# Moving a semaphore credit from ahead of the operand preparation to behind it, in three GEMM helpers

## Chip, cores and metric

The kernel runs on one core of one Trainium2 chip. The metric is the device time in microseconds (us), lower is better. TensorE (PE) does the matrix products; VectorE (DVE), ScalarE (ACT) and GpSimd (POOL) do elementwise work; SyncE (SP) issues transfers. Each engine has an instruction stream of its own, and the streams meet only through semaphores.

## The reference

Two transformer-like blocks run one after the other on 1024 tokens of width 1024, all in float32. The first block has two layers, each with 256 further context tokens (1280 in all in its first layer). What matters here is where a large product follows a cheap elementwise step:

```python
# first block, each of two layers
y = jnp.concatenate([a_out * silu(ag), b_out * silu(bg), n_out * silu(ng)], axis=-1) @ w_out[l]
x = x + gate[:, None] * y
# second block
x = x + merged @ w_out[i]
h2 = rmsnorm(x, g_ffn[i])
u = causal_dwconv(h2 @ w_up[i], conv_w[i], conv_b[i])
x = x + (jax.nn.gelu(u[..., :D_FF], approximate=True) * u[..., D_FF:]) @ w_down[i]
ple_gate = jax.nn.sigmoid(rmsnorm(x, g_ple[i]) @ w_ple_gate[i])
x = x + ple_gate * (p[i] @ w_ple_up[i])
```

## The kernel before

Every float32 operand of a product is held as two tiles, a rounded high part and the rest (`hi`, `lo`), and each product is three matmuls: hi·hi (L265), hi·lo (L266), lo·hi (L267). A product computes 128 output features at a time (one "weight tile") for all tokens, in chunks of 512 columns (`MAIN` is two of them, `BOTH` adds one of 256), over `nk` tiles of the contraction, mostly 8.

The weight tiles come in pairs, b = 0 and 1, each with its half of the accumulator `acc`. For the first pair, SP loads the raw weights (L198 to L200) and either `part_first` on DVE splits them (L220 rounds, L222 subtracts; three pieces: two halves of tile 0, then tile 1) or, in stages with a "maker", `first_weights_high` on ACT (L230) and `first_weights_low` on POOL (L238) do. Later pairs are split by POOL in `part_weights` (L252, L254), which waits until the products that used the buffer are done (`acc_ready`).

A maker prepares the activations of the product tile by tile, k = 0 to 7, while the product may already run. There are two kinds. `Gated` (stages A and B below) multiplies each tile by a gate on DVE (L1797); ACT rounds it to `hi` (L1783), DVE makes the `lo` of even tiles (L1800) and POOL of odd ones (L1790). `Norm` (stages C and D) scales each tile by gain and reciprocal root mean square on DVE (L500), rounds on ACT (L482), and makes `lo` on DVE (L503) and POOL (L488). In these stages `multiply` puts the contraction index k outermost for the first pair, and waits ahead of each k until that one tile is ready:

```python
pe.sem_inc(acc_ready, 2)
if maker:
    maker.tensor(pe)
    pe.wait_ge(w.parted, 4)
    pe.wait_ge(acc_free, 2)
    for k in range(nk):
        maker.ready(pe, k)
```

Without a maker, PE waits for the first half of weight tile 0 and `acc_free` of 1, and does tile 0 and then tile 1 whole.

`acc_free` is the credit that says how many accumulator halves are free. It rises by one whenever DVE or ACT has drained a half, and it is given 2 at the start by the engine that drains: DVE in `gemm_residual` (L395), ACT in `gemm_gated_residual` (L1927) and in `feed_forward_up` (L2988, there named `raw_ready`). These three lines are the ones that the change moves. `gemm_store` (L342) and `gemm_merge` are not touched; `gemm_merge` gives its credit behind `part_first` already (L1999).

The stages that the three functions run, in the order of time, are named here for what follows:

- A: `gemm_residual` with `Gated`, `w_out` of layer 0, 1280 columns
- B: the same for layer 1, 1024 columns
- E: `gemm_residual` without a maker, `w_out_2`
- C: `feed_forward_up` with `Norm`, first part of `w_up_2` (its two later parts have no maker)
- F, G, H: `gemm_residual` without a maker, three parts of `w_down_2`; H has 6 tiles of the contraction instead of 8
- D: `gemm_gated_residual` with `Norm`, the last stage

Each stage ends with a barrier of all engines.

Of the kernel before, what the change touches and what calls it, by code (L numbers as in the profile page):

```python
# [208 lines left out]
def in_turn(w_of):  # L209
    return lambda i, b: w_of(2 * i + b)  # L210
# [97 lines left out]
def flat(ap):  # L308
    return ap.rearrange("p a n -> p (a n)")
# [40 lines left out]
def gemm_residual(pg, cn, w_of, n, rhs, x, parts, nk, store=None, squares=None, maker_in=None):  # L350

    nc = pg.nc
    chunks = BOTH if len(parts) == 2 else MAIN
    width = sum(cn for c0, cn, scale in parts)
    with ExitStack() as st:
        w = Weights(pg, st, nk)
        maker = maker_in(st) if maker_in else None  # L360
        acc_ready, acc_free, stored = pg.sem("acc_ready"), pg.sem("acc_free"), pg.sem("stored")
        sq_ready, sq_added = pg.sem("squares_ready"), pg.sem("squares_added")
        mean_ready, rms_ready, inverted = pg.sem("mean_ready"), pg.sem("rms_ready"), pg.sem("inverted")
        if squares:
            total, ring = squares[0], squares[1:]
        with nc.Block() as block:
            @block.sync
            def _(sp):
                stream_weights(sp, in_turn(w_of), w, 2 if maker else n)
                if maker:  # L370
                    maker.sync(sp)
                    with sp.Fori(1, n // 2) as i:
                        for b in range(2):
                            sp.wait_ge(w.parted, 2 * i + b + 1)
                            sp.dma_start(w.raw[:, b], in_turn(w_of)(i, b)).then_inc(w.loaded[b], 16)

            @block.tensor
            def _(pe):
                multiply(nc, pe, w, rhs, pg.acc, chunks, nk, acc_ready, acc_free, n, maker=maker)
                if squares:  # L380
                    pe.wait_ge(sq_added, n - 1)
                    for t in range(width // P):
                        mm = nc.tensor.matmul(pg.aux[:, 0, t:t + 1], total[:, t * P:(t + 1) * P], cn["mean"][:, 0:1], start=True, stop=True)
                    mm.then_inc(mean_ready, 1)

            @block.gpsimd
            def _(pool):
                if maker:
                    first_weights_low(nc, pool, w)
                    maker.gpsimd(pool)  # L390
                part_weights(nc, pool, w, acc_ready, n)

            @block.vector
            def _(dve):
                dve.sem_inc(acc_free, 2)  # L395
                if maker:
                    maker.vector(dve)
                    maker.operands(dve)
                else:
                    part_first(nc, dve, w)  # L400

                def add_squares(t):
                    dve.wait_ge(sq_ready, t + 1)
                    if t >= 2:
                        dve.wait_ge(sq_added, t - 1)
                    nc.vector.tensor_tensor(total, total, ring[t % 2], ALU.add).then_inc(sq_added, 1)

                for t in range(n):
                    dve.wait_ge(acc_ready, t + 3)
                    for c0, cn, scale in parts:  # L410
                        tile = x[:, t, c0:c0 + cn]
                        up = nc.vector.scalar_tensor_tensor(tile, pg.acc[:, t % 2, c0:c0 + cn], 1.0 if scale is None else scale(t), tile,
                                                            ALU.mult, ALU.add)
                    up.then_inc(acc_free, 1)
                    if squares and t >= 2:
                        add_squares(t - 1)
                if squares:
                    add_squares(n - 1)
                    dve.wait_ge(rms_ready, 1)
                    nc.vector.reciprocal(pg.rstd[:, 0:width // P], pg.rstd[:, 0:width // P]).then_inc(inverted, 1)  # L420
                    dve.wait_ge(inverted, 1)

            @block.scalar
            def _(act):
                if maker:
                    first_weights_high(nc, act, w)
                    maker.scalar(act)
                for t in range(n if store is not None or squares else 0):
                    act.wait_ge(acc_free, t + 3)
                    if store is not None:  # L430
                        act.dma_start(store[:, t, :], x[:, t, 0:SEQ]).then_inc(stored, 16)
                    if squares:
                        if t >= 3:
                            act.wait_ge(sq_added, t - 2)
                        nc.scalar.activation(ring[t % 2] if t else total, x[:, t, 0:width], ACT.Square).then_inc(sq_ready, 1)
                if squares:
                    act.wait_ge(mean_ready, 1)
                    nc.scalar.activation(pg.rstd[:, 0:width // P], pg.aux[:, 0, 0:width // P], ACT.Sqrt, bias=cn["eps"][:]).then_inc(rms_ready, 1)
                if store is not None:
                    act.wait_ge(stored, 16 * n)  # L440
# [1457 lines left out]
def gemm_gated_residual(pg, w_of, n, rhs, y, x, store, maker_in):  # L1898

    nc = pg.nc  # L1900
    with ExitStack() as st:
        w = Weights(pg, st, KD)
        gate = pg.sbuf(st, "gate", [P, 2, SEQ])
        rstd_all = pg.sbuf(st, "rstd", [P, SEQ])
        maker = maker_in([gate[:, 0], gate[:, 1]], rstd_all[:])
        acc_ready, acc_free = pg.sem("acc_ready"), pg.sem("acc_free")
        gated, added, stored = pg.sem("gated"), pg.sem("added"), pg.sem("stored")
        with nc.Block() as block:
            @block.sync
            def _(sp):  # L1910
                stream_weights(sp, in_turn(w_of), w, n)

            @block.tensor
            def _(pe):
                multiply(nc, pe, w, rhs, pg.acc, MAIN, KD, acc_ready, acc_free, n, maker=maker)

            @block.gpsimd
            def _(pool):
                first_weights_low(nc, pool, w)
                maker.gpsimd(pool)  # L1920
                part_weights(nc, pool, w, acc_ready, n)

                pool.wait_ge(stored, 16 * n)

            @block.scalar
            def _(act):
                act.sem_inc(acc_free, 2)  # L1927
                first_weights_high(nc, act, w)
                maker.scalar(act)
                with act.Fori(0, n // 2) as i:  # L1930
                    for b in range(2):
                        act.wait_ge(acc_ready, 2 * i + b + 3)

                        act.wait_ge(added, 2 * i + b + 1)
                        nc.scalar.activation(gate[:, b], pg.acc[:, b, 0:SEQ], ACT.Sigmoid).then_inc(acc_free, 1)  # L1935
                        act.wait_ge(added, 2 * i + b + 3)
                        act.dma_start(flat(store[:, bass.ds(2 * i + b, 1), :]), flat(x[:, bass.ds(2 * i + b, 1), :])).then_inc(stored, 16)

            @block.vector
            def _(dve):  # L1940
                maker.vector(dve)
                dve.sem_inc(added, 2)
                with dve.Fori(0, n // 2) as i:
                    for b in range(2):
                        t = 2 * i + b
                        dve.wait_ge(acc_free, t + 3)
                        nc.vector.tensor_tensor(gate[:, b], gate[:, b], flat(y[:, bass.ds(t, 1), :]), ALU.mult).then_inc(gated, 1)  # L1947
                        dve.wait_ge(gated, t + 1)
                        tile = flat(x[:, bass.ds(t, 1), :])
                        nc.vector.tensor_tensor(tile, tile, gate[:, b], ALU.add).then_inc(added, 1)  # L1950
# [1005 lines left out]
def feed_forward_up(pg, h, conv, conv_b, t0, n, g, maker_in=None):  # L2956
# [5 lines left out]
    with ExitStack() as st:  # L2962
# [4 lines left out]
        acc_ready, raw_ready, raw_used = pg.sem("acc_ready"), pg.sem("raw_ready"), pg.sem("raw_used")  # L2967
        cleared, conv_done, gelu_done = pg.sem("cleared"), pg.sem("conv_done"), pg.sem("gelu_done")
        gated, rounded, g_parted = pg.sem("gated"), pg.sem("rounded"), pg.sem("g_parted")
        with nc.Block() as block:  # L2970
# [14 lines left out]

            @block.scalar
            def _(act):
                act.sem_inc(raw_ready, 2)  # L2988
                if maker:
                    first_weights_high(nc, act, w)  # L2990
                    maker.scalar(act)
                with act.Fori(0, n) as i:
                    for b in range(2):
                        act.wait_ge(acc_ready, 2 * i + b + 3)
# [221 lines left out]
```

## Time and profile before

| | us |
|---|---|
| median of 3 runs | 4318.18 |
| the three runs | 4309.67, 4318.26, 4318.18 |
| the profiled execution: its time | 4309.67 |
| the profiled execution: span of its instructions | 4307.8 |
| PE busy in that span | 3677.5 (85%) |
| DVE, ACT, POOL busy | 2014.7, 1146.2, 1527.3 |
| mean granted TensorE clock, as a share of 2.4 GHz | 0.923 |

A row of the timeline has the start in us from the beginning of the span, the duration in us, the engine, the source line, the operation, the tiles it writes and reads with shapes, and in brackets the idle time ahead of it and what ended it. "x2" says that two instructions were merged into one row. DVEq and ACTq are the sequencers of DVE and ACT: instructions there are semaphore and register work, which the engine's datapath does not see.

### The profile page before, as it was taken

How to read it: one execution, taken by the hardware profiler on the slowest of the kernel's cores; microseconds unless marked ns; L12 is line 12 of the kernel's file. 1: busy time of each engine (PE TensorE's matmuls, PEld its weight loads, DVE VectorE, ACT ScalarE, POOL GpSimd, SP SyncE). 2: the span in 40 equal slices, each digit the busy share in tenths (PEclk: the TensorE clock that was granted, in tenths of full speed). 3: DMA queues.
4: the chain of work that ended last, by engine and by line, in shares of the span. 5: the costliest groups of instructions: out<-in, count | busy, mean ns of one | idle time of the engine just before them, and what ended most of it. 6: DMA issues, size and time to landing. Idle time of an engine off the chain costs nothing. (4 is left out here: it accounts for less than half of the span.)

```text
span 4307.8 us, 58653 instructions
## 1 busy us (share of the span) xinstructions
PE 3677.5 (85%) x24448; PEld 2699.0 (63%) x24448; DVE 2014.7 (47%) x2027; ACT 1146.2 (27%) x1570; POOL 1527.3 (35%) x803
## 2 busy tenths in 40 slices
PE   5999798697799798587999997866878889989878
PEld 1788333176678533366777776743467777877766
DVE  2443566463443465653449404454552651643525
ACT  1214344042213344131235312224410320110112
POOL 1232266014233266023336534413432422422223
PEclk8999799798899899798999999887989899999989
DMA  5011000404111000122211220010041111111111
GB/s 197 30 35 67 8 1 2 148 2 155 55 40 57 27 1 1 33 98 85 73 69 49 86 91 4 4 69 0 1 148 47 49 39 49 49 39 45 38 44 68
DMA packets 93885, 226.43 MB, mean 53 GB/s; under 512 B 28496, under 2 KB 38096, under 8 KB 92640
## 3 DMA queue, kind: packets, MB, share of 16 engines
q1 hardware_dynamic: 83584, 189.62, 13.1%
q10 hardware_dynamic: 10080, 33.61, 2.1%
q8 instruction: 169, 2.77, 0.3%
q14 instruction: 52, 0.43, 0.0%
HBM read 184.37 MB, written 38.83 MB: 52 GB/s over the span
## 5 line engine op out<-in xcount | busy, mean ns | idle before, releaser
L265 PE MATMUL acc<-h_hi,weights_hi 128*128 128x512 f32 (+1 forms) x1152 | 452.9, 393 | 85.8 <-DVE h_lo L1800 41.1
L266 PE MATMUL acc<-h_lo,weights_hi 128*128 128x512 f32 (+1 forms) x1152 | 450.5, 391 | 0.0
L252 POOL TENSOR_TENSOR weights_hi<-weights,ones 128x1024 fp32r<-128x1024 f32 (+3 forms) x100 | 175.2, 1752 | 774.9 <-PE acc L267 774.9
L267 PE MATMUL acc<-h_hi,weights_lo 128*128 128x512 f32 (+1 forms) x1152 | 449.4, 390 | 0.0
L1540 PE MATMUL acc<-h_hi,weights_hi 128*128 128x512 f32 (+1 forms) x928 | 366.9, 395 | 24.2 <-DVE h_lo L1716 18.2
L1542 PE MATMUL acc<-h_hi,weights_lo 128*128 128x512 f32 (+1 forms) x928 | 340.5, 367 | 0.0
L1541 PE MATMUL acc<-h_lo,weights_hi 128*128 128x512 f32 (+1 forms) x928 | 340.0, 366 | 0.0
L945 DVE TENSOR_REDUCE part_max<-aux 128x2 f32<-128x856 f32 (+5 forms) x234 | 237.8, 1016 | 207.9 <-PE aux L811 142.1
L265 PEld LDWEIGHTS acc<-h_hi,weights_hi 128*128 128x128 f32 x1152 | 222.3, 193 | 134.1 <-issue 66.3
L2166 PE MATMUL acc<-h_hi,weights_hi 128*128 128x512 f32 x672 | 274.4, 408 | 25.1 <-DVE h_lo L2444 15.1
L1576 POOL TENSOR_TENSOR weights_hi<-weights,ones 128x1024 fp32r<-128x1024 f32 x44 | 85.7, 1947 | 518.9 <-PE acc L1542 406.6
L1730 DVE RECIPROCAL arena<-arena 128x512 f32<-128x512 f32 (+1 forms) x48 | 141.8, 2953 | 264.7 <-ACT arena L1686 264.7
L2168 PE MATMUL acc<-h_hi,weights_lo 128*128 128x512 f32 x672 | 263.6, 392 | 0.0
L2167 PE MATMUL acc<-h_lo,weights_hi 128*128 128x512 f32 x672 | 263.4, 392 | 0.0
L267 PEld LDWEIGHTS acc<-h_hi,weights_lo 128*128 128x128 f32 x1152 | 222.0, 193 | 44.9
L266 PEld LDWEIGHTS acc<-h_lo,weights_hi 128*128 128x128 f32 x1152 | 222.5, 193 | 43.9
L254 POOL TENSOR_TENSOR weights_lo<-weights,weights_hi 128x1024 fp32r<-128x1024 f32 (+3 forms) x100 | 239.6, 2396 | 7.8
L926 ACT ACTIVATE probs<-acc 128x1024 f32<-128x1024 f32 (+1 forms) x168 | 168.7, 1004 | 256.6 <-PE acc L844 234.0
L855 PE MATMUL acc<-probs,v_tok 128*64 128x512 f32 (+3 forms) x864 | 221.4, 593 | 2.3 <-DVE inverse L965 2.3
L1540 PEld LDWEIGHTS acc<-h_hi,weights_hi 128*128 128x128 f32 x928 | 176.7, 190 | 66.6 <-issue 31.5
L811 PE MATMUL aux<-k_twice,q_both_parts 64*128 64x428 f32 (+5 forms) x468 | 115.6, 490 | 112.5 <-DVE part_max L945 39.0
L1541 PEld LDWEIGHTS acc<-h_lo,weights_hi 128*128 128x128 f32 x928 | 177.0, 191 | 40.7 <-issue 13.4
(409 smaller groups left out, 7624.4 us busy)
## 6 DMA issues: line engine op xcount, KB each, us to landing
weights<-in_w_in SPq DMA_DIRECT2D x44, 512.0 KB, 3.5
weights<-in_w_up SPq DMA_DIRECT2D x41, 512.0 KB, 3.4
weights<-in_w_mod SPq DMA_DIRECT2D x6, 2048.0 KB, 7.9
weights<-in_w_mod ACTq DMA_DIRECT2D x6, 2048.0 KB, 7.9
weights<-in_w_out SPq DMA_DIRECT2D x21, 512.0 KB, 3.5
arena<-in_x SPq DMA_DIRECT2D x2, 4096.0 KB, 21.0
mixer_gates<-arena SPq DMA_DIRECT2D x32, 256.0 KB, 2.0
x_between<-arena ACTq DMA_DIRECT2D x16, 512.0 KB, 2.6
```

The lines of the kernel that those rows point to most:

```text
L254: nc.gpsimd.tensor_tensor(w.lo[:, b], w.raw[:, b], full(w.hi[:, b]), ALU.subtract).then_inc(w.parted, 1)
L265: nc.tensor.matmul(out, w.hi[:, b, k, :], hi[:, kr, cols], start=(k == 0), stop=False)
L266: nc.tensor.matmul(out, w.hi[:, b, k, :], lo[:, kr, cols], start=False, stop=False)
L267: return nc.tensor.matmul(out, w.lo[:, b, k, :], hi[:, kr, cols], start=False, stop=(k == nk - 1))
L855: mm = nc.tensor.matmul(outs[blk % 2][halves[hh], skip:qn], pairs[p].v(t, hh), probs[:, e % ring, hh, skip:qn], start=i == 0, stop=e == bl ...
L945: nc.vector.tensor_reduce(part_max[:, b % 2, j, :, i:i + 1], max_tile(m)[:, :, 0:cw], AX_X, ALU.max, negate=True).then_inc(max_done, 1)
L1540: nc.tensor.matmul(out, w_hi[:, b, k, :], hi[:, k, cols], start=(k == 0), stop=False)
L1541: nc.tensor.matmul(out, w_hi[:, b, k, :], lo[:, k, cols], start=False, stop=False)
L1542: return nc.tensor.matmul(out, w_lo[:, b, k, :], hi[:, k, cols], start=False, stop=(k == KD - 1))
L2166: nc.tensor.matmul(out, w_hi[:, b, k, :], hi[:, k, at], start=(k == 0), stop=False)
L2167: nc.tensor.matmul(out, w_hi[:, b, k, :], lo[:, k, at], start=False, stop=False)
L2168: return nc.tensor.matmul(out, w_lo[:, b, k, :], hi[:, k, at], start=False, stop=(k == KD - 1))
```

## The change

Three credits move down by a few lines. In `gemm_residual` DVE gives `acc_free` its 2 behind the maker's work and the wait for the maker's loads (stages A and B), or behind `part_first` (stages E to H). In `gemm_gated_residual` (D) and `feed_forward_up` ACT gives it behind the rounding of the first weights and of all eight tiles; without a maker `feed_forward_up` gives it where it did.

```diff
             @block.vector
             def _(dve):
-                dve.sem_inc(acc_free, 2)
                 if maker:
                     maker.vector(dve)
                     maker.operands(dve)
                 else:
                     part_first(nc, dve, w)
+                dve.sem_inc(acc_free, 2)
...
             @block.scalar
             def _(act):
-                act.sem_inc(acc_free, 2)
                 first_weights_high(nc, act, w)
                 maker.scalar(act)
+                act.sem_inc(acc_free, 2)
...
             @block.scalar
             def _(act):
-                act.sem_inc(raw_ready, 2)
                 if maker:
                     first_weights_high(nc, act, w)
                     maker.scalar(act)
+                act.sem_inc(raw_ready, 2)
```

## Rows read from the trace of the kernel before

**Rows 1.** Page of the profile, busy time, share and instructions of PE.

```profile
PE 3677.5 (85%) x24448; PEld 2699.0 (63%) x24448; DVE 2014.7 (47%) x2027; ACT 1146.2 (27%) x1570; POOL 1527.3 (35%) x803
```

**Rows 2.** Waits of PE, stage C: total us, times, longest.

```profile
PE acc L265 <- DVE h_lo L503: 9.1, 1, 9.1
PE acc L265 <- POOL weights_lo L254: 3.2, 1, 3.2
```

**Rows 3.** Timeline of stage A, four engines.

```profile
998.00 0.77 PE L265 MATMUL acc<-h_hi,weights_hi 128*128 128x512 f32 x1 [16.38 <-DVE h_lo L1800]
...
1019.59 5.68 DVE L1797 TENSOR_TENSOR arena<-arena 128x1280 f32<-128x1280 f32 x2
...
1021.11 1.26 ACT L1783 CAST h_hi<-arena 128x1280 fp32r<-128x1280 f32 x1 [1.54 <-DVE arena L1797]
...
1025.19 1.48 DVE L1800 TENSOR_TENSOR h_lo<-arena,h_hi 128x1280 fp32r<-128x1280 f32 x1
...
1031.33 0.40 PE L265 MATMUL acc<-h_hi,weights_hi 128*128 128x512 f32 x1
...
1034.81 0.40 PE L265 MATMUL acc<-h_hi,weights_hi 128*128 128x512 f32 x1
...
1035.06 1.90 POOL L252 TENSOR_TENSOR weights_hi<-weights,ones 128x1024 fp32r<-128x1024 f32 x1 [5.41 <-PE acc L267]
```

**Rows 4.** Timeline of stage B.

```profile
1909.76 0.76 PE L265 MATMUL acc<-h_hi,weights_hi 128*128 128x512 f32 x1 [15.20 <-DVE h_lo L1800]
...
1927.46 1.05 ACT L1783 CAST h_hi<-arena 128x1024 fp32r<-128x1024 f32 x1 [1.23 <-DVE arena L1797]
...
1938.92 1.90 POOL L252 TENSOR_TENSOR weights_hi<-weights,ones 128x1024 fp32r<-128x1024 f32 x1 [4.51 <-PE acc L267]
```

**Rows 5.** Timeline of stage C.

```profile
3357.48 0.77 PE L265 MATMUL acc<-h_hi,weights_hi 128*128 128x512 f32 x1 [9.14 <-DVE h_lo L503]
...
3369.00 4.65 DVE L500 SCALAR_TENSOR_TENSOR u<-xT,g_ffn,raw 128x1024 f32<-128x1024 f32 x2
...
3379.63 1.90 POOL L252 TENSOR_TENSOR weights_hi<-weights,ones 128x1024 fp32r<-128x1024 f32 x1 [2.42 <-PE acc L267]
...
3380.94 1.01 ACT L2996 COPY raw<-acc 128x1024 f32<-128x1024 f32 x1
```

**Rows 6.** Timeline of stage D.

```profile
4206.45 0.77 PE L265 MATMUL acc<-h_hi,weights_hi 128*128 128x512 f32 x1 [10.91 <-DVE h_lo L503]
...
4217.98 4.65 DVE L500 SCALAR_TENSOR_TENSOR gate<-xT,g_ple,rstd 128x1024 f32<-128x1024 f32 x2
...
4229.08 1.90 POOL L252 TENSOR_TENSOR weights_hi<-weights,ones 128x1024 fp32r<-128x1024 f32 x1 [2.88 <-PE acc L267]
```

**Rows 7.** Window over the first pair of stage C: busy us of each engine, granted clock, DMA.

```profile
3357.40:3380.80 23.40, 23.32 (x96) 19.00 (x96) 17.34 (x11) 7.47 (x7) 10.66 (x5) 0.93 0.00 1
```

**Rows 8.** DMA view of stage A: issues, KB each, median us to landing.

```profile
arena<-in_ctx SPq DMA_DIRECT2D x1, 1024.0 KB, 20.7
```

**Rows 9.** Sequencer instructions by line: duration ns, first and last start.

```profile
L1942 DVEq EVENT_SEMAPHORE  x1: 21/21/21, 4222.6 to 4222.6; - x1
...
L1999 DVEq EVENT_SEMAPHORE  x1: 21/21/21, 3146.6 to 3146.6; - x1
...
L2999 ACTq FUSED_REGOPS  x22: 43/43/43, 3379.7 to 4054.8; - x22
```

**Rows 10.** Timeline at the first product of `gemm_merge`, a stage not changed.

```profile
3146.78 0.76 PE L265 MATMUL acc<-y_hi,weights_hi 128*128 128x512 f32 x1 [22.78 <-DVEq L1999]
```

**Rows 11.** Timeline of stage E, then of stage H.

```profile
3245.98 0.79 PE L265 MATMUL acc<-merged_hi,weights_hi 128*128 128x512 f32 x1 [9.31 <-DVE weights_lo L222]
...
3248.51 1.23 DVE L222 TENSOR_TENSOR weights_lo<-weights,weights_hi 128x1024 fp32r<-128x1024 f32 x1
...
4078.36 0.79 PE L265 MATMUL acc<-g_hi,weights_hi 128*128 128x512 f32 x1 [12.80 <-DVE weights_lo L222]
...
4080.21 0.96 DVE L222 TENSOR_TENSOR weights_lo<-weights,weights_hi 128x768 fp32r<-128x768 f32 x1
```

## Prediction, made before the change was run

> **What bounds the kernel now.** The page of the profile comes first: PE is busy 85% of the span [rows 1], so its idle time is what can still be lost or won, and the other engines matter where PE waits for them. The waits of PE come second. In stage C, PE has two waits at `acc`: 9.1 us ahead of the first product, ended by the first `h_lo` of the maker, and 3.2 us ahead of the second pair of weight tiles [rows 2]. From there on it has none in the stage. Stages A, B and D look the same. So each of these stages is: a wait for the first prepared tile, the first pair of weight tiles at PE's speed while the maker prepares the rest, a short wait for POOL's split of the next weights, then PE alone to the end. Anything that delays the end of the first pair delays the whole stage, and the barrier behind it hands the delay on. The timeline comes third, for the moments at which the first pair starts and ends. In C the product starts at 3357.48, while DVE is still scaling the last two tiles from 3369.00 to 3373.65 [rows 5]: the reader should see that some 16 us of products lie beside the maker's work.
>
> **The change part by part.** Nothing is added or taken away but the place of one semaphore instruction of 21 ns [rows 9]. Its price is what PE may not do until it comes. Behind PE's wait for the credit are queued all matmuls of the first pair, then POOL's next split (L252 waits for `acc_ready`), the draining on DVE or ACT and the stores. The products no longer overlap the maker. The transfers don't move: SP's refetch of weights waits for `parted`, which the change does not touch, and so arrives earlier than needed.
>
> When does the credit arrive? It stands behind the maker's last instruction. `gemm_gated_residual` already has such an instruction in the trace: L1942, on DVE right behind the maker. It ran at 4222.6 [rows 9]; the last L500 ended at 4217.98 + 4.65 = 4222.63 [rows 6], and only then could the last L503 start. So it ran at the start of the instruction ahead of it, not at its end. The second witness is `gemm_merge`, which gives its credit behind the split of the weights: L1999 ran at 3146.6 [rows 9] and PE began at 3146.78, its wait put down to L1999 [rows 10]; so 0.18 us from credit to product. The third shows more: L2999 on ACT follows L2996 in the program and ran first at 3379.7 [rows 9], while the copy of L2996 started at 3380.94 [rows 5]. The sequencer had passed an instruction whose waits were met and whose engine was not free. It does not pass an unmet wait, or L1942 would stand much earlier.
>
> The Trainium skill, page "PSUM — Partial Sum Buffer", section "Engine vs sequencer instructions", says that semaphore instructions run on the sequencer, which waits only until earlier instructions are dispatched. By that rule the sum is the one below; with credits that come at completion it would be the 85 us of a rival. The trace agrees with it in all three places.
>
> I therefore take the credit at the time when the last maker instruction's own wait is met, and for the first pair these lengths. From PE's start to POOL's L252, which the first tile's end releases, C takes 3379.63 − 3357.48 = 22.15 us [rows 5] and D 4229.08 − 4206.45 = 22.63 [rows 6]; in neither does PE stop between, so I use 22.4 for an undisturbed pair of 1024 columns. About 1.6 us of it in C is the lower clock after idling: granted clock 0.93 over 23.4 us [rows 7], 0.07 × 23.4. Stage A has 1280 columns: 1034.81 − 1031.33 = 3.48 us per k at full clock [rows 3], eight of them 27.8, less half of one (the other tile's share of the last k) 1.7, plus 2.0 for the lower clock (nearest rows: C and D, which differ by 0.5) gives 28.1.
>
> - **A**: the last DVE instruction is the sixth tile's L1800. It waits for ACT's L1783, done at 1021.11 + 1.26 = 1022.37, and is then queued behind L1797, busy until 1025.27 [rows 3]. Credit 1022.37, product 1022.55, POOL released 1050.65 instead of 1035.06 [rows 3]: +15.6. The credit's other wait, for the maker's loads, is hidden: `in_ctx` lands 20.7 us after issue [rows 8], and it is issued while the first tile is gated, before PE's 998.0 [rows 3], so by 1018.7.
> - **B**: L1783 done at 1927.46 + 1.05 = 1928.51, product 1928.69, plus 22.4 is 1951.1 instead of 1938.92 [rows 4]: +12.2.
> - **C**: ACT's last rounding waits for DVE's 3373.65; product 3373.83, plus 22.4 is 3396.2 instead of 3379.63 [rows 5]: +16.6.
> - **D**: 4222.63, 4222.81, plus 22.4 is 4245.2 instead of 4229.08 [rows 6]: +16.1.
> - **E**: PE starts at 3245.98, after the first half tile; the last L222 starts at 3248.51, so 3248.69: +2.7. **H**: 4078.36 becomes 4080.39: +2.0 [rows 11]. F and G have E's shapes; I take 2.7 each. Together 10.1.
>
> The A and B terms already include a gain: there PE starts at 998.00 and 1909.76, waits for gates break the pair up, and 37.1 and 29.2 us pass before POOL is released [rows 3, 4]; in one piece it takes 28.1 and 22.4. Sum: 15.6 + 12.2 + 16.6 + 16.1 + 10.1 = 70.6, say 71 us. The profiled execution was 4309.67 us, its span 4307.8 and 1.9 around it; it would become 4381. The median of the runs shown is 4318.18, 8.5 above that execution; with the same 71 it becomes 4389, a ratio of 1.016.
>
> What the trace does not show is the credit's place in A and B. Bounds: if it waits until the queued L1800 starts, A pays 2.8 more (1025.19) and B an estimated 2.2 by its shorter tiles; if it waits for completion, A pays 4.3 more (1026.67), B about 3.4, C and D about 1.05 each (a rounding of 1024 columns [rows 4]), E to G 1.23 each and H 0.96 [rows 11], 14.5 in all. The lower clock at each start may cost 0.5 more or less per stage, 4 over eight. I take the earliest place because L2999 is the nearest row.
>
> **The rivals.**
> *Credit at completion.* 71 + 14.5 = 85 us, 4404. Against it: L1942 at 4222.6.
> *The sequencer runs past waits* (the case on the other side: not slower). If DVE and ACT queued the maker's instructions with unmet waits, the credit would come as far ahead as the queue is deep. It decides once the credit comes before the first prepared tile, at 998.0 in A or 3357.5 in C: then nothing moves and the time stays 4318. Against it: L1999 stood at 3146.6, behind six short instructions and their loads, and PE waited 22.8 us for it [rows 10]. The skill's page "Advanced Engine Details and Errata", section "Engine Queue Depths", gives 8 for these two engines; a queue of that depth filled past unmet waits would take E to H to no change, and L1942 does not look like it.
> *Slack behind the first pair.* If POOL had the next weights split in any case, the 3.2 us wait [rows 2] would shrink in A to D, at most 13 us in all: 4376. Against it: L252 is itself released by the first pair's end [rows 5], so it is late by the same amount.
> *The clock stays low.* PE now idles some 25 us longer ahead of A to D. If a whole pair then ran at 1.2 GHz instead of 2.4, its 0.93 × 23.4 = 21.8 us [rows 7] would double, less the 1.6 counted already: 20 us more each, 80 in all: 4469. Against it: `gemm_merge` started after 22.8 us of idling [rows 10] and PE's clock came back within the pair in C [rows 7]; a longer idle stretch starts from the same lower level.
>
> **How the numbers follow.** The forecast has 0.80, completion 0.08, the low clock 0.04, slack 0.05, running past waits 0.03. The predicted time is 4389. Its own terms give 71 − 4 to 71 + 5 + 4, so 4385 to 4398 from the median, 8.5 lower if the runs fall where the profiled execution did. With completion above and slack below the range is 4374 to 4408. About 0.2% is what a measurement can tell from no change, 8.6 us. Only the sequencer running past waits leaves the time within it; of its 0.03 I give 0.01 to faster, since the moved instruction also leaves DVE and ACT free a little earlier, and 0.02 to same. The other cases are all slower: 0.97.
>
> **What would show it.** PE's first product of A, B, C and D at 24.6, 18.9, 16.4 and 16.4 us later than now in its stage, and all 96 (A: 144) matmuls then without a gap. Products in E to H start 0.2 us after the last L222 starts. The wait ahead of the second pair stays near 3 us, and DVE, ACT and POOL keep their durations during the maker's work. PE's busy time is the same and its idle time longer by the sum. The prediction is wrong if credits come earlier than the maker's last wait, if A's credit stands at 1025 or later, or if the makers run at another pace with PE silent.

## The result, and the profile after

| | before | changed kernel |
|---|---|---|
| median, us | 4318.22 (4309.67 to 4327.59, 4 runs) | 4389.90 (4387.99 to 4392.88, 4 runs) |
| ratio, 95% interval | 1 | 1.0166 [1.0144, 1.0188] |
| the profiled execution: time, span | 4309.67, 4307.8 | 4394.93, 4393.1 |

The change costs 71.7 us by the medians; the interval of the ratio allows 62 to 81 us. The forecast was 4389, from +71.

The waits of PE come first, as they did before. These are the ones at L265 in the changed kernel, in total us, times and longest:

```profile
PE acc L265 <- DVEq L400: 133.5, 6, 40.2
PE acc L265 <- ACTq L1929: 27.0, 1, 27.0
PE acc L265 <- DVE weights_lo L222: 25.6, 3, 13.0
PE acc L265 <- ACTq L2991: 25.0, 1, 25.0
PE acc L265 <- DVEq L1999: 23.2, 1, 23.2
PE acc L265 <- POOL weights_lo L254: 12.3, 4, 3.2
```

In six stages the first product now waits for the credit on DVE's sequencer (L400), in C and D for the one on ACT's (L2991, L1929). Ahead of C's first product PE stood 9.1 us [rows 2], now 25.0. The wait for POOL's split of the second pair is the same as it was (at most 3.2 [rows 2]).

Now the moments. The next three fences are timelines of the changed kernel, first stage A:

```profile
991.69 0.33 SPq L198 DMA_DIRECT2D weights<-in_w_out  x1
...
1027.61 5.60 DVE L1797 TENSOR_TENSOR arena<-arena 128x1280 f32<-128x1280 f32 x2
...
1029.12 1.26 ACT L1783 CAST h_hi<-arena 128x1280 fp32r<-128x1280 f32 x1 [1.55 <-DVE arena L1797]
...
1030.55 0.76 PE L265 MATMUL acc<-h_hi,weights_hi 128*128 128x512 f32 x1 [40.21 <-DVEq L400]
...
1059.54 1.90 POOL L252 TENSOR_TENSOR weights_hi<-weights,ones 128x1024 fp32r<-128x1024 f32 x1 [22.00 <-PE acc L267]
```

ACT's rounding of tile 6, the last whose `lo` DVE makes, is done at 1029.12 + 1.26 = 1030.38, and PE begins 0.17 us later, while DVE is still gating tile 7 until 1027.61 + 5.60 = 1033.21. These rows answer to [rows 3]. Next come B (to set beside [rows 4]), C ([rows 5]) and D ([rows 6]). Of each the fence shows the first product and POOL's first split, and for B and C also the rounding on ACT that lets the credit go:

```profile
1951.79 1.04 ACT L1783 CAST h_hi<-arena 128x1024 fp32r<-128x1024 f32 x1 [1.23 <-DVE arena L1797]
...
1953.00 0.77 PE L265 MATMUL acc<-h_hi,weights_hi 128*128 128x512 f32 x1 [34.29 <-DVEq L400]
...
1975.98 1.90 POOL L252 TENSOR_TENSOR weights_hi<-weights,ones 128x1024 fp32r<-128x1024 f32 x1 [17.34 <-PE acc L267]
...
3421.24 1.05 ACT L482 CAST h_hi<-u 128x1024 fp32r<-128x1024 f32 x1
...
3421.36 0.77 PE L265 MATMUL acc<-h_hi,weights_hi 128*128 128x512 f32 x1 [25.02 <-ACTq L2991]
...
3444.03 1.90 POOL L252 TENSOR_TENSOR weights_hi<-weights,ones 128x1024 fp32r<-128x1024 f32 x1 [19.31 <-PE acc L267]
...
4291.47 0.77 PE L265 MATMUL acc<-h_hi,weights_hi 128*128 128x512 f32 x1 [26.98 <-ACTq L1929]
...
4314.31 1.90 POOL L252 TENSOR_TENSOR weights_hi<-weights,ones 128x1024 fp32r<-128x1024 f32 x1 [19.47 <-PE acc L267]
```

In C the product starts 0.12 us after ACT's last rounding starts, and 0.93 us before that rounding ends. Last, H (beside [rows 11]):

```profile
4149.54 0.96 DVE L222 TENSOR_TENSOR weights_lo<-weights,weights_hi 128x768 fp32r<-128x768 f32 x1
...
4149.72 0.77 PE L265 MATMUL acc<-g_hi,weights_hi 128*128 128x512 f32 x1 [14.98 <-DVEq L400]
...
4159.58 1.47 POOL L252 TENSOR_TENSOR weights_hi<-weights,ones 128x768 fp32r<-128x768 f32 x1 [41.82 <-PE acc L267]
```

To compare stages of two executions, each moment is taken from the stage's own start, SP's first issue at L198 (A: 982.97 before, 991.69 here). "First product" is PE's at L265, "release" is POOL's first L252, which the end of the first weight tile lets go. Changed kernel against before, in us:

| | A | B | C | D | E | F | G | H | sum |
|---|---|---|---|---|---|---|---|---|---|
| first product | +23.8 | +19.1 | +15.9 | +16.0 | +2.8 | +2.5 | +2.4 | +2.2 | |
| release | +15.8 | +12.9 | +16.4 | +16.2 | +2.7 | +3.2 | +1.5 | +0.8 | 69.6 |
| release, forecast | +15.6 | +12.2 | +16.6 | +16.1 | +2.7 | +2.7 | +2.7 | +2.0 | 70.6 |

The last product of each stage is late by the same as its release, within 0.2 us. The two profiled executions differ by 85.3 us, not 70, since two stretches that the change does not touch came out 8.7 and 8.5 us longer (the sum would be 86.8; the 1.5 less is small differences of both signs). They are the one ahead of A and the one from B's release to `gemm_merge`. First before, then the changed kernel, as windows (length, busy us of PE, of the weight load, DVE, ACT and POOL, granted clock, DMA share, GB/s):

```profile
0.00:982.90 982.90, 824.28 (x4108) 513.88 (x4108) 480.01 (x611) 305.93 (x450) 298.89 (x168) 0.92 0.16 54
...
1938.90:3139.90 1201.00, 1015.13 (x11918) 776.34 (x11916) 554.42 (x511) 370.43 (x559) 486.00 (x271) 0.92 0.14 48
```

```profile
0.00:991.60 991.60, 834.72 (x4108) 521.03 (x4108) 480.07 (x611) 305.87 (x450) 298.63 (x168) 0.91 0.16 53
...
1975.90:3185.40 1209.50, 1023.58 (x11918) 779.91 (x11917) 553.77 (x511) 370.31 (x559) 484.90 (x271) 0.91 0.14 47
```

The same products took PE 10.4 and 8.5 us longer at a lower mean clock. This comes and goes: a second profiled execution of the changed kernel reached A at 982.5, but took 1215.6 us for the second stretch. Of the eight profiled executions in which the transfers of x stand as before, the one of the kernel before had the shortest second stretch. A stage is therefore compared with itself, and a whole execution only by medians.

### The profile page after: what moved, and what is told of

Read it like the earlier page. It is cut to its first block and busy times, and to the rows that moved or that the text cites. A ratio compares the mean times of both kernels' runs of the same rounds, so it can differ in the third digit from the quotient of the medians.

```text
span 4393.1 us, 58651 instructions
## 1 busy us (share of the span) xinstructions
PE 3688.7 (84%) x24448; PEld 2704.4 (62%) x24448; DVE 2013.8 (46%) x2027; ACT 1145.6 (26%) x1570; POOL 1525.1 (35%) x803
## 3 DMA queue, kind: packets, MB, share of 16 engines
q1 hardware_dynamic: 83584, 189.62, 12.8%
## 5 line engine op out<-in xcount | busy, mean ns | idle before, releaser
L265 PE MATMUL acc<-h_hi,weights_hi 128*128 128x512 f32 (+1 forms) x1152 | 450.7, 391 | 151.4 <-DVEq L400 74.5
L252 POOL TENSOR_TENSOR weights_hi<-weights,ones 128x1024 fp32r<-128x1024 f32 (+3 forms) x100 | 175.2, 1752 | 844.7 <-PE acc L267 844.7
L1540 PE MATMUL acc<-h_hi,weights_hi 128*128 128x512 f32 (+1 forms) x928 | 367.3, 396 | 24.6 <-DVE h_lo L1716 18.7
L265 PEld LDWEIGHTS acc<-h_hi,weights_hi 128*128 128x128 f32 x1152 | 221.4, 192 | 198.7 <-issue 141.1
L1541 PEld LDWEIGHTS acc<-h_lo,weights_hi 128*128 128x128 f32 x928 | 177.1, 191 | 40.7 <-issue 13.4
## 6 DMA issues: line engine op xcount, KB each, us to landing
arena<-in_x SPq DMA_DIRECT2D x2, 4096.0 KB, 20.6
```

Source lines behind the costliest of these rows:

```text
L265: nc.tensor.matmul(out, w.hi[:, b, k, :], hi[:, kr, cols], start=(k == 0), stop=False)
L1540: nc.tensor.matmul(out, w_hi[:, b, k, :], hi[:, k, cols], start=(k == 0), stop=False)
L1541: nc.tensor.matmul(out, w_hi[:, b, k, :], lo[:, k, cols], start=False, stop=False)
```

## The experiments

Each run stood beside runs of the kernel before on the same chip; the ratio is to those. The differences by stage are at the release, as in the table above.

**1. The credit moved in the maker stages alone.** The edit is against the changed kernel, and the stages without a maker get the credit early again:

```diff
                 if maker:
                     maker.vector(dve)
                     maker.operands(dve)
+                    dve.sem_inc(acc_free, 2)
                 else:
+                    dve.sem_inc(acc_free, 2)
                     part_first(nc, dve, w)
-                dve.sem_inc(acc_free, 2)
```

> The credit is moved in the four stages with a maker (A to D) and stays first in the stages without one (E to H). Theory (the loss is the overlap of products with the maker's work): before plus 60.5 us, a ratio of 1.014, with A +15.6, B +12.2, C +16.6, D +16.1 up to the release of POOL's first later split, and E to H unchanged. Rival (a fixed price per stage for a late start, such as the clock's restart): four of eight stages would carry about half, 36 us.

Measured: 4385.42 us against 4323.04, ratio 1.0146 [1.0130, 1.0161], +62.4. By stage A +15.9, B +13.0, C +16.1, D +16.6, together 61.6; E to H within 0.3 of nothing. The four maker stages carry nearly the whole loss.

**2. The credit moved in the stages without a maker alone.** The edit is against the kernel before:

```diff
-                dve.sem_inc(acc_free, 2)
                 if maker:
+                    dve.sem_inc(acc_free, 2)
                     maker.vector(dve)
                     maker.operands(dve)
                 else:
                     part_first(nc, dve, w)
+                    dve.sem_inc(acc_free, 2)
```

> The reverse: the credit is moved only in the four stages without a maker (E to H). Theory: before plus 10 us, 0.23%, with PE's first product in E to H 2.0 to 2.7 us later and 0.2 us behind the start of the last L222; A to D unchanged. Rival (the split is hidden, because PE reaches the second half tile late anyway): no change. Rival (fixed price per stage): 36 us.

Measured: 4328.50 against 4323.04, ratio 1.0013 [1.0003, 1.0023], +5.5. By stage E +2.8, F +3.6, G +1.3, H +0.9, together 8.6; B, C and D within 0.1, A −0.8 at the release. The 10.1 of the forecast is too much by either reading, though by the runs only just (the interval ends at 9.9 us). G and H pay about half of their terms although PE starts as late as forecast, +2.3 and +2.1. What shrank is the pair itself. The window from H's first product to its release, before, then in this kernel:

```profile
4078.36:4089.57 11.21, 11.21 (x38) 8.99 (x39) 2.48 (x5) 0.00 (x0) 0.00 (x1) 0.74 0.29 86
```

```profile
4102.87:4112.84 9.97, 9.97 (x38) 8.09 (x39) 0.82 (x2) 0.00 (x0) 0.00 (x1) 0.85 0.26 78
```

PE has no gap in either. The granted clock is a mean over two levels, 0.5 (1.2 GHz) and 1 (2.4 GHz), so what it lacks of 1, times the length, is the time lost to the lower one. It is 0.85 instead of 0.74: 0.26 × 11.21 = 2.9 us were lost before, 0.15 × 9.97 = 1.5 now. F's +3.6 has another source: its product came 3.5 us later in the stage, and its pair kept its 12.8 us.

**3. The credit at completion.** The changed kernel, with DVE and ACT waiting for the completion of their own last instruction ahead of each of the moved credits:

```diff
                     maker.operands(dve)
+                    dve.wait_ge(maker.even_parted, KD // 2)
                 else:
                     part_first(nc, dve, w)
+                    dve.wait_ge(w.parted, 4)
                 dve.sem_inc(acc_free, 2)
...
                 maker.scalar(act)
+                act.wait_ge(maker.rounded, KD)
                 act.sem_inc(acc_free, 2)
```

> The changed kernel with one wait more ahead of each of the three moved credits: for the completion of the maker's last own instruction of that engine, or of the last split. Theory (in the changed kernel the credit comes when the last instruction is dispatched): 14.5 us more than the changed kernel, 4404 where that is 4390: A 4.3, B 3.4, C and D 1.05 each, E to G 1.2 each, H 1.0. Rival (the credit comes at completion already): the same time as the changed kernel.

Measured: 4406.26 against 4323.04, ratio 1.0195 [1.0181, 1.0209], +83.2. First products came 28.8 (A), 22.1 (B), 16.8 (C) and 17.3 us (D) later than before, against 23.8, 19.1, 15.9 and 16.0 in the changed kernel. In this kernel's timeline of A, the last `h_lo` of DVE (L1800 of the others, L1802 here) and the first product:

```profile
1028.63 1.48 DVE L1802 TENSOR_TENSOR h_lo<-arena,h_hi 128x1280 fp32r<-128x1280 f32 x1
...
1030.25 0.77 PE L265 MATMUL acc<-h_hi,weights_hi 128*128 128x512 f32 x1 [45.17 <-DVEq L402]
```

Here the product follows the end, 1030.11. The changed kernel is not of this kind: its product in A came while DVE was still busy with the gating ahead of that instruction. By the ratios the step from the changed kernel to this one is 0.0029 of the time, 12.5 us, or 0.0051, 22 us, from that kernel's second set of runs (experiment 10), so the runs show a step but not its size. By stages it is 15.4 us at the releases (85.0 against 69.6) and 12.4 at the last products, where the forecast's bound had 14.5.

**4. The credit in the middle.** In A to D it is given after the fourth tile's work instead of the eighth's; E to H as in the changed kernel. The cut shows C and D; the same lines stand in the loop of `Gated` on DVE, with `credit` the increment that the changed kernel has behind the loop:

```diff
         for k in range(KD):
+            if k == 4:
+                credit()
             act.wait_ge(self.scaled, k + 1)
```

> The changed kernel, but the credit of A to D is given behind the maker's fourth tile instead of the eighth; E to H as in the changed kernel. Theory (the price is what of the maker's time is no longer shared with products): A +3.0, B +2.0, C +4.8, D +4.5 against before, with E to H 8 to 10: before plus 23 us, ratio 1.005. Rival (fixed price per stage once PE starts late): about 71 us as in the changed kernel. Rival (only the last tiles matter): about 10 us, no loss in A to D.

Measured: 4345.20 against 4323.04, ratio 1.0056 [1.0041, 1.0071], +22.2. By stage A +2.9, B +2.6, C +5.4, D +5.2, with E to H 24.6 together. What matters is the overlap between products and maker: with the credit after half of the tiles, A to D lose 16 us instead of 61. In A and B, where the first pair stalled on late gates anyway, the late start costs less than 3 us.

**5. PE kept busy while it waits.** The changed kernel with products into `aux` that nobody reads, from the first ready tile on: 95 in A, 70 in B, 60 in C and D.

```diff
         pe.wait_ge(w.parted, 4)
+        maker.ready(pe, 0)
+        for _ in range(maker.busy):
+            nc.tensor.matmul(aux[:, 0, 0:BANK], w.hi[:, 0, 0, :], hi[:, 0, 0:BANK], start=True, stop=True)
         pe.wait_ge(acc_free, 2)
```

> The changed kernel, but while PE waits for the credit of A to D it repeats one product of the first tile into an unused accumulator bank: 95 times in A, 70 in B, 60 in C and D, which takes most of the wait. Theory (the price is lost overlap plus PE's low clock at the later start, 1.6 to 2 us of each pair): the pair in A to D, from PE's first real product to the release of POOL, shrinks by 1.6 to 2 us (C from 22.7 to about 20.9), in all 7 us less than the changed kernel, 4383 where that is 4390. Rival (the longer idling costs more than that): over 20 us back. Rival (the clock plays no part): no gain, or a loss where the repeated products overrun the credit.

Measured: 4384.57 against 4322.69, ratio 1.0141 [1.0126, 1.0157], +61.9. The changed kernel's own intervals are [1.0144, 1.0188] and, below, [1.0125, 1.0163], so by runs a gain is not shown. By stages it is: from first product to release A took 26.5 us instead of 29.0, B 20.8 instead of 23.0, C 20.6 instead of 22.7, D 20.8 instead of 22.8. C's window between these two moments, in the changed kernel and then here:

```profile
3421.36:3444.03 22.67, 22.67 (x92) 18.60 (x93) 1.01 (x3) 0.92 (x1) 2.36 (x1) 0.91 0.00 1
```

```profile
3418.47:3439.11 20.64, 20.64 (x93) 17.09 (x92) 0.82 (x3) 0.74 (x1) 2.40 (x1) 1.00 0.00 0
```

0.09 × 22.67 = 2.0 us is the whole difference of the two lengths, so the lower clock at the start of a pair costs 2.0 us in C. A gained nothing, since its credit came 2.4 us later in the stage than the changed kernel's: DVE stood longer at the fourth gate tile (why that tile came later was not looked into). The wait and the first product in this kernel, then the wait in the changed one, by their timelines:

```profile
1016.05 1.49 DVE L1803 TENSOR_TENSOR arena<-arena 128x1280 f32<-128x1280 f32 x1 [11.80 <-DMA arena<-mixer_gates]
...
1028.76 0.50 PE L265 MATMUL acc<-h_hi,weights_hi 128*128 128x512 f32 x1 [1.41 <-DVEq L403]
```

```profile
1017.89 1.49 DVE L1797 TENSOR_TENSOR arena<-arena 128x1280 f32<-128x1280 f32 x1 [10.16 <-DMA arena<-mixer_gates]
```

PE still waited 1.41 us for the credit behind the 95 products, so they did not hold it back.

**6. The gates first.** Experiment 4 had shown how little A's early start is worth while gates come late, and DVE's wait of 10 us for one of them is seen just above. In the kernel before, SP issues three gate tiles, then the large transfers of x, then the other five gates behind them. This version puts x behind all eight gates, and changes nothing else of the kernel before:

```diff
-            if k == self.ring - 1:
+            if k == self.n - 1:
                 for to, source in self.loads:
```

> The kernel before, credit where it was, but in stages A and B SP issues the big loads of x behind the eighth gate tile instead of behind the third. Theory (PE's gap of 6.1 us in A and 4.1 us in B is the fourth gate tile queued behind x): the gaps go, A is 9 us shorter and B 6.7 us, before minus 15 us, a ratio of 0.9964. Rival (the loads of x then come too late for the draining on DVE): the wait moves to L412 and the gain is under 5 us.

Measured: 4317.94 against 4322.69, ratio 0.9987 [0.9978, 0.9996], −4.8. A's release is 5.8 us earlier and B's 4.5, together 10.3 where 15.7 were expected; by the medians a third of the 15 arrived, within an interval of 1.7 to 9.5. The stalls inside the first pair are gone, and A's 37.1 us from first product to release became 31.0. A new wait took much of the rest. DVE's first draining of `acc`, which needs the same end of the first weight tile as POOL's release, then that release, and the first issue of the next weights (L375, which in the kernel before was at 1014.84) in this kernel's timeline:

```profile
1028.79 3.34 DVE L412 SCALAR_TENSOR_TENSOR arena<-acc,mod,arena 128x1024 f32<-128x1024 f32 x4 [7.72 <-PE acc L267]
...
1031.25 1.89 POOL L252 TENSOR_TENSOR weights_hi<-weights,ones 128x1024 fp32r<-128x1024 f32 x1 [7.23 <-DMA weights<-in_w_out]
```

```profile
1027.41 8.66 SPq L375 DMA_DIRECT2D weights<-in_w_out  x3
```

POOL no longer waits for PE but for the weights, because SP stands at its wait for the loads of x before it goes on to them. DVE could begin 2.5 us before POOL: that much of the 3.2 us that A fell short is this wait.

**7. The same in the changed kernel.**

> The same edit on the changed kernel, where the credit waits for the loads of x as well. Theory (that wait is now covered only because x is early): the maker of A is done 10.5 us earlier, but x lands at about 1024 on the scale of the trace before, so the credit comes then and not at 1012, and B's comes at about 1933 instead of 1928.5: the changed kernel plus 2 to 8 us. Rival (the credit is set by the maker's pace alone): the changed kernel minus 18 us.

Measured: 4398.23 against 4322.69, ratio 1.0174 [1.0158, 1.0190], +75.5. The interval overlaps the changed kernel's, so the runs do not show that it is slower than that one; they refute the gain of 18 us. First products of A and B came 41.0 and 35.6 us after their stages' starts, with the changed kernel at 38.9 and 33.0, though the maker's own work was done earlier. ACT's last rounding of A (tile 7) and the product, in this kernel's timeline:

```profile
1024.92 1.26 ACT L1783 CAST h_hi<-arena 128x1280 fp32r<-128x1280 f32 x1 [2.84 <-DVE arena L1797]
...
1032.10 0.77 PE L265 MATMUL acc<-h_hi,weights_hi 128*128 128x512 f32 x1 [42.39 <-DVEq L400]
```

All eight tiles were rounded at 1026.18, and the product began 5.9 us later. By then DVE's last work was done too (the `lo` of tile 6, by 1026.29), and of what stands ahead of the credit only the wait for the loads was left. The last of them was issued at 1014.84 and took 17.1 us, until 1031.94; the credit stands at 1032.0. The forecast had called it hidden; with the gates ahead of x its cover is gone.

**8. The gates first, and the row statistics copied earlier.** Experiment 6, and in C and D ACT's two copies of the statistics moved ahead of its rounding of the first weights (the cut shows D):

```diff
                 act.sem_inc(acc_free, 2)
+                maker.spread_rows(act)
                 first_weights_high(nc, act, w)
```

> The kernel before with the loads of x behind the gate tiles, and in C and D ACT copies the spread reciprocals (L479) ahead of rounding the first weights (L230). Theory (in C and D the maker starts late because L479 stands behind L230, which waits for weights): A 9 us and B 6.7 us shorter as in the run with the first edit alone, C and D 2 us shorter each, before minus 20 us, a ratio of 0.9954. Rival (the first product then waits for the split of the weights instead): C and D unchanged, ratio 0.9964.

Measured: 4316.72 against 4322.69, ratio 0.9980 [0.9971, 0.9989], −6.0. A −6.9, B −4.0, C +0.8, D −1.1 at the release, with the last products of C and D at −0.8 and −2.7. D's first product is 2.1 us earlier, C's only 0.5. By the medians less than a third of the 20 us that were expected; by the last products of A to D, 14 us.

**9. Gates and x in turn.** The loads of x are cut into tiles and issued one behind each gate from the third on, and SP does not wait for them ahead of the next weights. The edit of experiment 8 in C and D is in this kernel too:

```diff
+        self.loads = [(to[:, t, :], source[:, t, :]) for t in range(self.n) for to, source in loads]
...
-            if k == self.n - 1:
-                for to, source in self.loads:
+            tiles = {0: 0, 1: 0}.get(k, 1) if k < self.n - 1 else self.n
+            for _ in range(tiles * self.per_tile):
+                if self.queued:
+                    to, source = self.queued.pop(0)
                     sp.dma_start(to, source).then_inc(self.loaded, 16)
-        sp.wait_ge(self.loaded, 16 * len(self.loads))
```

> The kernel before with the gate and residual loads taken apart: the x loads of the Gated makers are issued tile by tile behind the gate tiles from the third gate tile on, and the issuing engine no longer waits for all of them ahead of the weight refetch; in the Norm makers of stages C and D the copies into the ring stand ahead of the statistics. Theory (the waits that the earlier versions left were the late gate tile and the refetch held back behind the x loads): A's first pair is released about 9 us earlier than before, the gap ahead of the second pair is back at about 3.1 us, B about 6.7 us earlier, C 0.8 to 2 us, D 2.7 us; about 20 us below the kernel before, ratio 0.9953. Rival (gates and x share the transfer engines, so a later gate tile or the sum with x comes late in either order): no more than the earlier version gave, ratio 0.998.

Measured: 4306.04 against 4323.69, ratio 0.9964 [0.9950, 0.9978], −17.7, the fastest kernel of the study. A −8.8, B −5.5, C −0.4, D −1.2 at the release, the last products −9.0, −7.1, −0.4 and −2.8. The wait for the weights that experiment 6 brought is gone, and the first pair has no stall. In this kernel's timeline of A, the first issue of the next weights is back at 1013.29, the release is PE's to give again, and the second pair waits 2.81 us:

```profile
1013.29 0.96 SPq L375 DMA_DIRECT2D weights<-in_w_out  x2
```

```profile
1030.44 1.89 POOL L252 TENSOR_TENSOR weights_hi<-weights,ones 128x1024 fp32r<-128x1024 f32 x1 [5.17 <-PE acc L267]
```

```profile
1034.90 0.79 PE L265 MATMUL acc<-h_hi,weights_hi 128*128 128x512 f32 x1 [2.81 <-POOL weights_lo L254]
```

A met the forecast of this run, and B at its last product. C gave less than the 0.8 to 2 us named, and D the 2.7 at its last product but not at the release. That is the case opposite to the change: the first pair started as early as before, and the maker kept up with it.

**10. The changed kernel again, on experiment 9's chip.**

> The changed kernel once more, on the same chip as the run above. If the losses belong to the change and not to one execution: ratio 1.0166 within 0.002, pool releases of the first pairs against the kernel before at +15.8 (A), +12.9 (B), +16.4 (C), +16.2 (D), +2.8 (E), +3.2 (F), +1.5 (G), +0.8 (H) within 0.5 us each. If F, G and H differ by chance of one execution, these three come out between +1 and +3.5 in another order.

Measured: 4387.52 against 4323.69, ratio 1.0144 [1.0125, 1.0163], +63.8. By stage A +15.6, B +12.3, C +16.7, D +16.4, E +2.7, F +3.3, G +1.4, H +0.9, sum 69.3. All are within 0.6 us of the first execution, so the odd sizes of F, G and H are not the chance of one execution. A's last product came 14.1 us later than before, not 15.6, so the tail of a stage can vary by more than its first pair.

## Why the prediction was right, and which terms were off

**The mechanism.** The loss is the lost overlap between the first pair and the maker. Experiment 1 puts 61.6 us of it into A to D, experiment 4 gives most of that back with half of the overlap, and in the changed kernel the releases and the last products moved together. The rival of a fixed price per stage is out, as it had 36 us for each of experiments 1 and 2 and 71 for experiment 4. So there was no slack behind the first pair: its successor still waits up to 3.2 us for POOL, as in [rows 2]. The makers kept their pace beside a silent PE: in A, DVE gates its last two tiles in 5.60 us (5.68 before), and a rounding on ACT takes 1.26 in both.

**When the credit comes.** The forecast took the time at which the last maker instruction's own wait is met. The product stood 0.17 us behind that moment in A and 0.12 us behind ACT's last start in C. The Trainium skill, page "PSUM — Partial Sum Buffer", section "Engine vs sequencer instructions", has semaphore instructions wait for the dispatch of earlier ones; the trace agrees, with a credit in A that came while the `lo` of tile 6, ahead of it in DVE's program, was still queued behind the gating of tile 7. The two later places for A, at the start of the queued L1800 and at its end, are both refuted in the changed kernel, as they are in B, where L1800 started at 1954.99 and the product had begun at 1953.00. Experiment 3 shows what the second place costs. That the sequencer runs past unmet waits is refuted by the eight waits of PE for the credit.

**A and B.** The release came within 0.2 us of the forecast in A and 0.7 in B, but in A from two errors that cancel: the first product was 0.7 us earlier in its stage than forecast (+23.8 for +24.6) and the pair 0.9 longer (29.0 for 28.1). In B the product was 0.2 late and the pair 0.6 longer (23.0 for 22.4). The second execution had 28.5 and 22.5, so half a microsecond here is chance. The wait for the maker's loads was hidden, as forecast, and with more room than its bound of 1018.7 says: in the timeline of the kernel before, `in_ctx` was issued ahead of all gating, and with the 20.7 us of [rows 8] it had landed at 1008.2.

```profile
987.49 4.20 SPq L1764 DMA_DIRECT2D arena<-in_ctx  x1
```

**C and D.** Products +15.9 and +16.0 for +16.4, pairs 22.7 and 22.8 for 22.4. The sum is right to 0.2 us each.

**E to H, the mis-sized terms.** The forecast took E's delay for F and G too, and let the pair keep its length: 10.1 us. By stages it is 8.3, by the runs of experiment 2 it is 5.5. E is right. F pays 3.2, G 1.5 and H 0.8, with first products at +2.5, +2.4 and +2.2. The step that failed is the unchanged pair behind it: F's went from 12.8 to 13.5 us, G's from 13.6 to 12.7, H's from 11.2 to 9.9, with PE never idle in it. The granted clock moved with the length: H's from 0.74 to 0.86, and in the windows of F and then G, each before and then in the changed kernel, from 0.87 to 0.82 and from 0.82 to 0.88:

```profile
3551.63:3564.45 12.82, 12.82 (x50) 10.50 (x51) 3.08 (x5) 0.00 (x0) 0.00 (x0) 0.87 0.29 93
...
3618.54:3632.08 13.54, 13.54 (x50) 10.97 (x51) 1.09 (x2) 0.00 (x0) 0.00 (x0) 0.82 0.24 75
...
3836.76:3850.36 13.60, 13.60 (x50) 11.01 (x51) 3.09 (x5) 0.00 (x0) 0.00 (x1) 0.82 0.28 88
...
3907.03:3919.77 12.74, 12.74 (x50) 10.38 (x51) 1.09 (x2) 0.00 (x0) 0.00 (x0) 0.88 0.24 77
```

What the clock lacks of 1, times the length, changes by +0.8, −0.9 and −1.5 us in F, G and H, and the lengths by +0.7, −0.9 and −1.4. The forecast had allowed 0.5 us per stage for this. G's and H's pairs were shorter in each of the six profiled executions in which their credit was moved to the same place. F's has no such order: it took 12.8 to 13.6 us in those and 12.7 to 13.4 where its credit stayed. With the credit at completion G's pair was 13.9 again and H's 9.9. Why the lower level lasts longer from one starting moment than from another was not found; a probe that moves one start in small steps was not run.

**PE's busy time** was forecast the same. It rose by 11.2 us, from 3677.5 to 3688.7 for the same 24448 products. The rows show 18.9 of it (10.4 and 8.5) in two stretches that the change leaves alone, so the rest fell by 7.7. The forecast treated the whole of PE's busy time as a property of the program; it also follows the clock of the execution.

**The clock stays low** was the dearest rival, at 20 us per stage. After 25.0 us of waiting C's pair had a granted clock of 0.91, against 0.93 after 9.1 us [rows 2, 7]. Experiment 5 sizes the whole effect at 2 us in each of B, C and D and 2.5 in A.

**The median.** The range 4374 to 4408 held. It leaned on the right thing: the 71 us were added to the median of the runs and not to the profiled execution, which was 8.5 us below it; the sum against that execution gave 4381, and the profiled one after was 4394.93. That 4389 and 4389.90 lie within 1 us is luck. The four runs of the kernel before spread over 18 us, and experiment 10 gave +63.8 for the same two kernels. What the evidence supports is the price by stages, 69.6 and 69.3 us in two executions against 70.6, and a total within some 10 us.

## What to carry to other kernels

A credit or any other semaphore signal belongs where its condition holds, not where its engine happens to be free: behind a producer's loop it turns a pipelined start into a serial one, at the price of the part of the consumer's work that lay beside the loop. That price can be read ahead of time from two rows, the consumer's first start and the moment when the last wait ahead of the signal is met. Before a transfer is moved back in a queue, look at every wait of its issuer that stands behind it: experiments 8 and 9 differ in such a wait and in cutting the loads, and by 0.16% of the time (on two chips, with intervals that touch; the last products of A and B are 2.1 and 3.1 us earlier in the second).

## What the runs showed that was not expected

- An 11.21 us stretch of 38 recorded products in H took 9.86 us when it started 2.2 us later in its stage, with the same work and PE busy throughout (granted clock 0.74 and 0.86):

```profile
4149.72:4159.58 9.86, 9.86 (x38) 8.05 (x39) 0.83 (x2) 0.00 (x0) 0.00 (x0) 0.86 0.25 76
```

- Stretches of 1200 us that no edit touched took 1201.0, 1209.5 and 1215.6 us in three of the profiled executions, with PE's busy time at 1015.1, 1023.6 and 1029.8. A difference of 10 us between two single executions of this kernel says nothing.
- Issuing large loads behind small ones was worth 5.8 us in A as long as SP waited for them, and 8.8 us when it did not and they were cut into tiles. The same bytes moved in both, so the transfers' bandwidth was not what kept the gates late: the order in the queue was.
